# All large transfers of an eight-core transformer block in one queue, four modulation units moved to the second feed-forward

### Which function is being tuned?

```python
silu_c = jax.nn.silu(c)
for i in range(2):
    sh1, sc1, g1, sh2, sc2, g2 = jnp.split((silu_c @ ada_w[i] + ada_b[i])[:, None, :], 6, axis=-1)
    h = modulate(rmsnorm(x, norm_mix[i]), sh1, sc1)          # h * (1 + scale) + shift
    if i == 0:      # latent attention over tokens and context, 8 heads
        y, _ = mla_mixer(h, h_c, w_dq, q_norm, w_uq, w_dkv, kv_norm, w_ukv, w_o, ang_row, ang_col, False)
    else:           # w_out(B * conv3(C * v)), with B, C, v = h @ w_in
        y = short_conv(h, conv_w_in, conv_w, conv_w_out)
    x = x + g1 * y
    x = x + g2 * swiglu(modulate(rmsnorm(x, norm_ffn[i]), sh2, sc2), w_gate[i], w_up[i], w_down[i])   # 2816 wide
return rmsnorm(x, final_norm)
```

### Which lines change?

SP issues the late units too, between the weight units; a late unit after the attention is issued right behind the weight unit that takes the slot of the unit in whose place VectorE frees the ring (`unit_at`). Attention takes 18 late units where it took 20, hid0 10 where it took 8; the four of hid1 are issued at hidden tiles 4, 8, 11, 14 and used at 9, 13, 16, 19, where before they were used at 1, 4, 7, 10. In the opening, dkv is queued behind the first four modulation units and multiplied by its scale later on VectorE, the second spread goes into other PSUM banks ahead of the second turned unit, and the first compressed tile waits for dkv pair by pair.

```diff
-LATE_GAPS, LATE_TILE = (2, 2, 2, 1), (4, 5, 4, 5, 4, 5, 4, 2)
-LATE_HID0, LATE_DOWN0 = (4, 6, 8, 11, 13, 15, 18, 20), (0, 2, 4)
-LATE_CONV, LATE_HID1 = (0, 2, 4, 6, 7), (1, 4, 7, 10)
+HELD = 4
+HELD_AT, LATE_HELD = (4, 8, 11, 14), (9, 13, 16, 19)
+LATE_GAPS, LATE_TILE = (0, 2, 2, 2), (4, 4, 4, 4, 4, 4, 4, 2)
+LATE_HID0, LATE_DOWN0 = (1, 3, 5, 7, 9, 11, 13, 15, 18, 20), (0, 2, 4)
+
+
+def unit_at(place):
+
+    stage, n = place
+    return {"wo": 0, "hid0": B_WO + 2 * KD * n, "down0": B_WO + 2 * FT * KD + FT * n,
+            "conv": B_WO + B_FFN + 3 * KD * n, "hid1": B_WO + B_FFN + B_CONV + 2 * KD * n}[stage] // UNIT
+
+
+LATE_CONV, LATE_HID1 = (0, 2, 4, 6, 7), LATE_HELD
 
...
 LATE_ATT = (sum(LATE_GAPS) + sum(LATE_TILE)) // 2
+STREAM_PLACES = ([("hid0", n) for n in LATE_HID0] + [("down0", n) for n in LATE_DOWN0] + [("conv", n) for n in LATE_CONV]
+                 + [("hid1", n) for n in LATE_HELD])
+ISSUES = STREAM_PLACES[:LATE_UNITS - HELD - LATE_ATT - ADA_SLOTS] + [("hid1", n) for n in HELD_AT]
...
+SPREAD = (6, 4)
...
         ada_in(0)
+        ada_in(1)
         sp.dma_start(vecs[:], vec).then_inc(in_vec, 16)
-        ada_in(1)
-        sp.dma_start(dkv[:], w_dkv).then_inc(in_dkv, 16)
         ada_in(2)
         ada_in(3)
+        sp.dma_start(dkv[:], w_dkv).then_inc(in_dkv, 16)
         x_in(0)
         sp.dma_start(x[:], x_own).then_inc(in_xo, 16)
...
+        def late_in(v):
+            if v < ADA_SLOTS:
+                sp.wait_ge(ada_e, 4 * v + 4)
+            else:
+                sp.wait_ge(ada_d, 2 * (v - ADA_SLOTS) + 2)
+            sp.dma_start(ada_ring[:, v % ADA_SLOTS, :, :], ada[2 * EARLY + v].rearrange("p (a n) -> p a n", a=2))\
+                .then_inc(in_late[v % ADA_SLOTS], 16)
+
...
         w_in(0)
-        for chunk in range(N_CHUNK):
+        late_in(0)
+        for chunk in range(4):
             sp.wait_ge(kv_mm, 2 * chunk + 2)
             sp.wait_ge(tok_ss, chunk + 1)
             w_in(chunk + 1)
+            if chunk > 0:
+                late_in(chunk)
+
+        sp.wait_ge(kv_mm, 2 * N_CHUNK)
+        sp.wait_ge(tok_ss, N_CHUNK)
+        w_in(N_CHUNK)
 
         sp.wait_ge(q_mm, QT)
         sp.wait_ge(bias_mm, 1)
         sp.wait_ge(dkv_set, EARLY)
         sp.wait_ge(dkv_c_set, EARLY)
-        for u in range(N_CHUNK + 1, N_CHUNK + 3):
-            w_in(u)
+        w_in(N_CHUNK + 1)
+        late_in(4)
+        w_in(N_CHUNK + 2)
+        late_in(5)
 
         sp.wait_ge(q_mm, Q_ABS + HEADS)
-        for u in range(N_CHUNK + 3, SLOTS_X):
-            w_in(u)
-
+        for v, u in ((6, 8), (8, None), (10, 9), (12, None), (14, 10), (16, None)):
+            late_in(v)
+            late_in(v + 1)
+            if u:
+                w_in(u)
+        late_in(18)
         sp.wait_ge(pt_mm, 3 * TILES)
         w_in(SLOTS_X)
+        late_in(19)
         sp.wait_ge(pv_mm, TILES - 1)
         w_in(SLOTS_X + 1)
         sp.wait_ge(pv_mm, TILES)
-        for u in range(SLOTS_X + 2, UNITS):
+        w_in(SLOTS_X + 2)
+        late_in(20)
+        w_in(SLOTS_X + 3)
+        late_in(21)
+        v = LATE_ATT + ADA_SLOTS
+        for u in range(SLOTS_X + 4, UNITS):
             w_in(u)
+            while v < LATE_UNITS and unit_at(ISSUES[v - LATE_ATT - ADA_SLOTS]) + SLOTS - 1 <= u:
+                late_in(v)
+                v += 1
+        assert v == LATE_UNITS
...
-            if t < LT:
-                pe.wait_ge(dkv_set, EARLY)
-            else:
+            if t == KT - 2:
                 pe.wait_ge(dkv_c_set, EARLY)
             pe.wait_ge(in_x[t // 2], 16)
             at = t % 2 * P
             for k in range(KD):
+                if t == 0 and k % 2 == 0:
+                    pe.wait_ge(dkv_set, k // 2 + 1)
                 last = mm(ps[:, kv_bank(t), 0:KVW], xt[:, t // 2, k, at:at + P],
                           (dkv_l if t < LT else dkv_c)[:, k, :], start=k == 0, stop=k == KD - 1)
...
         spread(0)
         turned_unit(0)
+        spread(1)
         turned_unit(1)
         rows(0)
         turned_unit(2)
@@ -575,18 +626,13 @@
         turned_unit(3)
         columns(1)
         rows(2)
-        pe.wait_ge(turn_a, 6)
-        pe.wait_ge(turn_d, 6)
-        spread(1)
         columns(2)
         rows(3)
         columns(3)
 
-        pe.wait_ge(in_dkv, 16)
...
+        act.wait_ge(cs_mm, 2)
+        nc.scalar.copy(cs[1][:], flat[:, SPREAD[1] * 512:SPREAD[1] * 512 + D]).then_inc(cs_a, 1)
         for u in range(1, EARLY):
             turned_out(u)
             rows_out(u - 1)
-        act.wait_ge(cs_mm, 2)
-        nc.scalar.copy(cs[1][:], flat[:, 6 * 512:6 * 512 + D]).then_inc(cs_a, 1)
...
+        def scaled_dkv(u):
+
+            k = 2 * u
+            dve.wait_ge(in_dkv, 16)
             dve.wait_ge(sc_set, u + 1)
-            TT(dkv_l[:, k:k + 2, :], dkv[:, k:k + 2, :], sv2[:, k:k + 2, 0:1].broadcast_to([P, 2, KVW]), ALU.mult)                .then_inc(dkv_set, 1)
+            TT(dkv_l[:, k:k + 2, :], dkv[:, k:k + 2, :], sv2[:, k:k + 2, 0:1].broadcast_to([P, 2, KVW]), ALU.mult)\
+                .then_inc(dkv_set, 1)
 
...
         spread_out(0)
         turned_out(0)
         turned_out(1)
+        turned_out(2)
         dve.wait_ge(in_vec, 16)
-        dve.wait_ge(in_dkv, 16)
         columns_out(0)
-        turned_out(2)
+        turned_out(3)
         columns_out(1)
-        turned_out(3)
         columns_out(2)
+        for u in range(EARLY - 1):
+            scaled_dkv(u)
         columns_out(3)
+        scaled_dkv(EARLY - 1)
...
-        pool.wait_ge(in_x[N_CHUNK - 1], 16)
-        for u in range(LATE_UNITS):
-            if u < ADA_SLOTS:
-                pool.wait_ge(ada_e, 4 * u + 4)
-            else:
-                pool.wait_ge(ada_d, 2 * (u - ADA_SLOTS) + 2)
-            pool.dma_start(ada_ring[:, u % ADA_SLOTS, :, :], ada[2 * EARLY + u].rearrange("p (a n) -> p a n", a=2))\
-                .then_inc(in_late[u % ADA_SLOTS], 16)
 
```

More of the change, by code:

```diff
@@ L453, in rows @@
             pe.wait_ge(turn_d, 2 * u + 2)
-            if u >= 2:
+            if u == 0:
+                pe.wait_ge(cs_a, 1)
+            elif u >= 2:
                 pe.wait_ge(col_set, u - 1)
@@ L536, in token_rows @@
         def token_rows(c):
-            pe.wait_ge(*((tok_sd, c) if c > 0 else (cs_a, 1)))
+            if c > 0:
+                pe.wait_ge(tok_sd, c)
             pe.wait_ge(sq_add, c + 1)
@@ L555, in spread @@
             for k in range(KD):
-                last = mm(flat[:, 6 * 4 * P + k * P:6 * 4 * P + (k + 1) * P],
+                at = SPREAD[n] * 4 * P + k * P
+                last = mm(flat[:, at:at + P],
                           c32[:, k, n:n + 1].broadcast_to([P, P]), ident, start=True, stop=True)
@@ L588, in _ @@
             if c == 1:
-                pe.wait_ge(cs_a, 1)
                 norm_sum(N_QUERY, KD, 0)
@@ L1187, in columns_out @@
             STT(out=sv2[:, k:k + 2, :], in0=sc2[:, k:k + 2, :], scalar=1.0,
-                in1=norm_w[:, k:k + 2].unsqueeze(2).broadcast_to([P, 2, 2]), op0=ALU.add, op1=ALU.mult)                .then_inc(sc_set, 1)
+                in1=norm_w[:, k:k + 2].unsqueeze(2).broadcast_to([P, 2, 2]), op0=ALU.add, op1=ALU.mult)\
+                .then_inc(sc_set, 1)
+        def scaled_dkv(u):
+            k = 2 * u
+            dve.wait_ge(in_dkv, 16)
             dve.wait_ge(sc_set, u + 1)
-            TT(dkv_l[:, k:k + 2, :], dkv[:, k:k + 2, :], sv2[:, k:k + 2, 0:1].broadcast_to([P, 2, KVW]), ALU.mult)                .then_inc(dkv_set, 1)
+            TT(dkv_l[:, k:k + 2, :], dkv[:, k:k + 2, :], sv2[:, k:k + 2, 0:1].broadcast_to([P, 2, KVW]), ALU.mult)\
+                .then_inc(dkv_set, 1)
         def turned_out(u):
@@ L1202, in spread_out @@
             dve.wait_ge(cs_mm, n + 1)
-            nc.vector.tensor_copy(cs[n][:], flat[:, 6 * 512:6 * 512 + D]).then_inc(cs_d, 1)
+            nc.vector.tensor_copy(cs[n][:], flat[:, SPREAD[n] * 512:SPREAD[n] * 512 + D]).then_inc(cs_d, 1)
         def shift_unit(c):
```

### Where does the old version spend its time?

How to read it: one execution, slowest core, us unless ns; L and a number is a source line. 1 busy time by engine, 2 the same in 40 slices (tenths; PEclk the granted TensorE clock), 3 DMA queues, 4 the chain that set the end, 5 groups by cost and what they waited for, 6 DMA issues and landing times.

```text
span 496.3 us, 9660 instructions; the slowest of 8 cores (492.3 to 496.3 us)
## 1 busy us (share of the span) xinstructions
PE 463.1 (93%) x3484; PEld 419.6 (85%) x3484; DVE 248.7 (50%) x586; ACT 113.7 (23%) x281; POOL 26.3 (5%) x49
## 2 busy tenths in 40 slices
PE   7679989799879999999999999999979999999994
PEld 6568979556546899999999999999868888889993
DVE  2268878868588643464544431777725222010112
ACT  3242535543343532001012000100112111112000
POOL 0030100001011100000000000000000000000000
PEclk9888989899989999999999999999999999999998
DMA  7999999999999999999999999999999999999501
GB/s 187 328 332 333 328 332 334 335 337 331 337 316 279 312 333 335 334 323 335 328 329 330 327 338 331 335 333 332 336 321 343 334 333 337 333 342 320 207 1 42
DMA packets 22446, 152.77 MB, mean 308 GB/s; under 512 B 2416, under 2 KB 3840, under 8 KB 4352
## 3 DMA queue, kind: packets, MB, share of 16 engines
q1 hardware_dynamic: 16640, 110.21, 67.0%
q0 software_dynamic: 5760, 41.95, 25.3%
HBM read 151.62 MB, written 0.52 MB: 307 GB/s over the span
## 4 chain that ended last, share of the span: by engine, by line
PE 60%; DMA 16%; SPq 10%; DVE 7%; issue 5%; ACT 1%; DVEq 0%; another core or an unknown queue 0%; ACTq 0%; POOLq 0%
PE ps L784 28%; PE ps L806 14%; DMA wx<-stream 10%; SPq L346 9%; DMA ada_ring<-ada 6%; PE ps L690 3%; PE ps L503 2%; PE ps L719 2%; PE ps L697 2%; PE ps L712 1%; PE ps L847 1%; PE ps L446 1%; DVE ada_ring L1161 1%; DVE spare L1214 1%; PE ps L519 1%
## 5 line engine op out<-in xcount | busy, mean ns | idle before, releaser
L1161 DVE SCALAR_TENSOR_TENSOR ada_ring<-ada_ring,cs_l 128x1024 f32<-128x1024 f32 x80 | 94.6, 1220 | 9.6 <-DMA ada_ring<-ada 9.0
L784 PE MATMUL ps<-h,wx 128*128 128x131 f32 (+2 forms) x832 | 95.0, 275 | 1.1 <-DMA wx<-stream 1.1
L784 PEld LDWEIGHTS ps<-h,wx 128*128 128x128 f32 x832 | 94.2, 189 | 1.3 <-issue 1.3
L784 PE MATMUL ps<-hid,wx 128*128 128x128 f32 (+1 forms) x512 | 58.6, 275 | 3.3 <-DMA wx<-stream 2.3
L784 PEld LDWEIGHTS ps<-hid,wx 128*128 128x128 f32 x512 | 57.8, 191 | 3.8 <-issue 3.6
L806 PE MATMUL ps<-wx,sq 128*128 128x256 f32 x240 | 53.8, 379 | 0.0
L806 PEld LDWEIGHTS ps<-wx,sq 128*128 128x128 f32 x240 | 44.5, 190 | 6.3
L1390 DVE SCALAR_TENSOR_TENSOR x<-ps,mods,x 128x130 f32<-128x130 f32 (+1 forms) x32 | 11.2, 352 | 62.5 <-PE ps L784 61.6
L1518 POOL DMA_DIRECT2D ada_ring<-ada x40 | 21.3, 533 | 299.6 <-DVE ada_ring L1161 269.7
L784 PE MATMUL ps<-h,wk 128*128 128x131 f32 (+1 forms) x320 | 36.3, 274 | 0.0
L784 PE MATMUL ps<-hid,wk 128*128 128x130 f32 (+1 forms) x320 | 36.2, 275 | 0.0
(11 more groups left out here) (192 smaller groups left out, 506.0 us busy)
## 6 DMA issues: line engine op xcount, KB each, us to landing
wx<-stream SPq DMA_DIRECT2D x61, 1024.0 KB, 35.1
ada_ring<-ada POOLq DMA_DIRECT2D x40, 1024.0 KB, 12.0
wk<-stream SPq DMA_DIRECT2D x25, 1024.0 KB, 34.4
ada_ring<-ada SPq DMA_DIRECT2D x8, 1024.0 KB, 17.5
xt<-x_all SPq DMA_DIRECT2D x5, 1024.0 KB, 20.6
uq_w<-attn_w SPq DMA_DIRECT2D x1, 2048.0 KB, 36.1
dq_w<-attn_w SPq DMA_DIRECT2D x1, 1024.0 KB, 26.2
dkv<-w_dkv SPq DMA_DIRECT2D x1, 768.0 KB, 13.4
```

The costliest lines, as they stand in the source:

```text
L784: last = mm(ps[:, g % BANKS, 0:cols], weight(), a, start=k == 0, stop=k == len(parts) - 1)
L1161: STT(out=row, in0=row, scalar=1.0, in1=cs[0][:], op0=ALU.mult, op1=ALU.mult, accum_out=mods[:, col:col + 1]).then_inc(ada_d, 1)
```

### How fast was the old version?

| | |
|---|---|
| time, two runs | 499.85 and 520.43 us, median 510.14 us |
| the profiled execution's own time | 497.8 us |
| its span on the slowest core | 496.3 us |
| spans of the eight cores | 492.3 to 496.3 us |
| granted TensorE clock of the cores | 0.973 to 0.983 |
| TensorE busy | 463.1 us (93%) |
| VectorE busy | 248.7 us (50%) |
| DMA | 152.77 MB, mean 308 GB/s |
| SP's queue | 110.21 MB, 67.0% of 16 engines |
| GpSimd's queue | 41.95 MB, 25.3% of 16 engines |

### Faster or slower?

Run time went up by 3.0%.

The changed kernel took 514.18 us in the median of 11 runs, the kernel before 509.75 us in the median of 10 run beside it; the ratio is 1.0301, with a 95% interval of 1.0264 to 1.0337.

The account below looks back on a forecast made before the run. DMA and TensorE were both taken to run near their limit; 3 us in the opening, 5 us in attention and 4 us from 345 to 375 us sum to 12 us off 497.8 us, giving 486 us, from 478 to 496.

Parts of the forecast that it names:

- The step that failed: Second feed-forward: the held units land after 375 us, where TensorE sets the pace and DMA has room; no cost counted.
- The way to end slower that the prediction named: Attention: a unit waiting for a ring place holds all weights behind it, about 503 us; chance of ending slower 0.06.
- Opening: Start of the kernel: second spread moves into an earlier wait, dkv leaves the way of modulation units 2 and 3; 3 us.
- From there to the end of attention: Attention, 118 to 140 us: two modulation units fewer due and no bulk weights beside them take back 5 us.
- The wait for weights near 365 us: From 345 to 375 us: TensorE's idle time, mostly for weights, is paid for by holding units back; 4 us.
- Holding four units back: Before 375 us: takes out 4.2 MB, 12.6 us of DMA, paying for 4 us and letting the other 8 us through.

### Why was the prediction wrong?

The prediction was 486 us, 12 us less than the profiled 497.8 us, with 478 to 496 us as its range; the kernel became 3.0% slower (2.6 to 3.4%).

**The main cause: the four modulation units held for the second feed-forward are used before they land.** They are issued at hidden tiles 4, 8, 11 and 14 and used at 9, 13, 16 and 19. A wide group takes 3.56 us (71.4 us for 20), so five tiles give 17.8 us, and the first unit had 15.7 us in the trace; but in SP's queue, behind the weights already waiting there, they took 26.7 to 34.9 us to land. VectorE runs in program order, so it stopped 25.5 us at them, the hidden values behind them did not come, and TensorE stopped for 20.0 us, 16.7 us of it at the first unit. The 20 wide groups took 94.2 us instead of 71.4: on one core, 7.8 us gained ahead of them less 22.8 us lost in them is the 15.0 us by which their last matmul came later. With the same transfers and only the use moved behind the last tile they took 71.0 us and the kernel 0.982 of the time before; with the four units issued earlier in the same queue 0.985; with them issued at the same places through another queue, where they landed in 11.8 us, the profiled execution took 485.9 us, where the kernel before took 492.9 to 495.0 us on that chip.

**The step that failed** is the sentence that the held units land after 375 us, "where TensorE sets the pace and DMA has room": it took their landing to be hidden behind TensorE's work and put its cost at nothing, and TensorE waited 20.0 us. It counted bytes: four units are 12.6 us of DMA, and DMA had that much to spare before the end. That count was right, as the run with only the use moved shows: TensorE never waited for a weight in this stage. But the DMA share of 0.39 that it gave as the room is that of the last 46 us; from 375 to 450 us, where the units had to land, the kernel before had 0.99. What was not asked is when each unit lands against when it is used. The rows that answer it stood on the page of the kernel before (the last number is the median from issue to landing in us):

```profile
wx<-stream SPq DMA_DIRECT2D x61, 1024.0 KB, 35.1
ada_ring<-ada POOLq DMA_DIRECT2D x40, 1024.0 KB, 12.0
```

Weights in SP's queue took 35 us, late units in GpSimd's queue 12 us. Moving the units from the one to the other nearly triples their landing time (a median of 33.9 us for the four), and five tiles do not cover it.

**The way to end slower that the prediction named**, at about 503 us, was a late unit in attention that waits for its ring place and holds up the weights queued behind it. It was near the mechanism (order in one queue) but had the victim wrong: no wait of TensorE for weights was left in the changed kernel; it was the late unit that stood behind the weights.

**The other terms**, by core 3 before and after:

| start of | before | after | ahead |
|---|---|---|---|
| first query product | 68.4 us | 62.3 us | 6.1 us |
| output projection | 172.0 us | 162.8 us | 9.2 us |
| wide groups | 377.1 us | 369.3 us | 7.8 us |
| last wide matmul | 448.5 us | 463.5 us | -15.0 us |

- Opening (the second spread and the load of dkv moved out of the way), forecast 3 us: 6.1 us by the first query product. The direction was read rightly, the forecast is half the size, and what made it twice as large stays open, as no run took the opening alone.
- From there to the end of attention (two late units fewer there), forecast 5 us: 3.1 us. VectorE's waits for late units in attention did not go: 7.1 us before, 9.6 us after.
- The wait for weights near 365 us, forecast 4 us: it did go, but in its stead TensorE waits 3.7 us for VectorE at the end of the convolution, and 1.4 us of the lead is lost on the way. The cause is the main one on a smaller scale: VectorE has just waited 8.6 us for the last late unit of the convolution, which took 35.5 us to land in SP's queue. The waits from 163 to 370 us (total, times, longest), changed kernel, core 3:

```profile
DVE ada_ring L1207 <- DMA ada_ring<-ada: 17.2, 5, 8.6
```

```profile
PE ps L830 <- DVE x L1445: 3.7, 1, 3.7
```

- Holding four units back, forecast as what pays for all the rest: it bought little. Issuing them in the convolution instead, in the same queue, cost 2.2 us of waiting for weights and left the kernel at 0.985 of the time before, against 0.982 with them held and used last, with overlapping intervals. Without the mistimed use the change comes near the forecast in direction, 1.5 to 1.8% instead of 2.4%, with neither run clear of 2%, but not by the road the prediction took for the most important part of it.

### What carries over to other kernels?

When a transfer moves into a queue that is kept full, charge it the landing time of that queue and not its share of the bandwidth: place its issue at least so many microseconds ahead of its use as the profile's column from issue to landing shows, or give it a queue of its own. An engine that is far from its limit (VectorE, 48 to 50% busy) still stops the one that is at its limit if it waits, in program order, for something that the other does not need yet; work whose result is needed last can be placed last. A lead of some microseconds in the earlier stages says nothing before the last stage has been read too.

### What did the runs show of the hardware?

After the gap of 16.7 us TensorE did not go on at its former pace. The windows of the changed kernel around it (core 3):

```profile
369.20:398.00 28.80, 28.80 (x140) 25.12 (x139) 4.53 (x16) 4.32 (x15) 0.00 (x0) 1.00 0.99 332
398.00:420.00 22.00, 5.34 (x26) 4.38 (x25) 3.00 (x6) 1.05 (x4) 0.00 (x0) 0.71 1.00 337
420.00:426.00 6.00, 6.00 (x19) 4.88 (x20) 0.35 (x1) 0.52 (x2) 0.00 (x0) 0.63 0.97 309
426.00:464.00 38.00, 34.63 (x164) 29.25 (x163) 10.04 (x21) 4.83 (x18) 0.00 (x0) 1.00 0.93 322
```

The granted clock was 1.00 (2.4 GHz) before the gap, 0.63 on average in the six microseconds after it, so partly at the lower level of 1.2 GHz, and 1.00 again from 426 us on. The same sixteen matmuls, in the first group after the gap and in the next (start us, length us, what):

```profile
420.10 5.74 PE L852 MATMUL ps<-wx,sq 128*128 128x256 f32 x16
425.78 3.62 PE L852 MATMUL ps<-wx,sq 128*128 128x256 f32 x16
```

They took 5.74 us there and 3.62 us elsewhere, so 2.1 us of the 22.8 us by which the wide groups grew were the clock and 20.0 us the waiting; 0.7 us are not accounted for.
